# A two-block model: the latents' norm moved from their projection into the scan, with the projection's weight loads

**Profiler page.** The page is one execution under the profiler, slowest core; times in us unless marked ns, Lnnn a source line. Parts: engine busy times, 40 slices in busy tenths (PEclk is TensorE's granted clock), DMA queues, the critical chain, the costliest instruction groups (busy, mean ns, idle before and its releaser), DMA issues. The chain is left out here.

```text
span 3108.6 us, 32433 instructions
## 1 busy us (share of the span) xinstructions
PE 2678.0 (86%) x11370; PEld 1817.1 (58%) x11370; DVE 1900.2 (61%) x3882; ACT 1276.5 (41%) x2760; POOL 670.3 (22%) x638
## 2 busy tenths in 40 slices
PE   6997777898888877799999998898997786899997
PEld 6974657334444332255555554797784355678886
DVE  5767736767777677777777776555645554433323
ACT  2213423544444354555566554443243253222221
POOL 2320000443443443434443444000000100000000
PEclk9996788999999999999999999899996998999999
DMA  5950014999999999999999999454220001123321
GB/s 202 326 189 1 1 71 146 414 418 402 420 421 417 409 411 421 418 407 418 419 413 417 411 419 409 150 184 136 90 68 3 36 1 68 68 97 101 100 97 61
DMA packets 131107, 750.80 MB, mean 242 GB/s; under 512 B 17296, under 2 KB 17824, under 8 KB 64624
## 3 DMA queue, kind: packets, MB, share of 16 engines
q0 software_dynamic: 81824, 575.43, 45.5%
q1 hardware_dynamic: 49120, 173.30, 16.2%
HBM read 746.57 MB, written 2.10 MB: 241 GB/s over the span
## 5 line engine op out<-in xcount | busy, mean ns | idle before, releaser
L1568 PE MATMUL peer_y<-rows,diag 128*128 128x512 f32 x2048 | 997.7, 614 | 174.5 <-ACT diag L1548 163.2
L1522 DVE CUSTOM_DVE_ANT_0 rows<-rows,hidden 128x1024 f32<-128x1024 f32 x512 | 627.6, 1226 | 373.3 <-DMA rows<-in_peer_table,experts 369.8
L1509 POOL DMA_INDIRECT rows<-in_peer_table,experts x512 | 589.9, 1152 | 1035.5 <-PE peer_y L1568 790.8
L1568 PEld LDWEIGHTS peer_y<-rows,diag 128*128 128x128 f32 x2048 | 363.4, 192 | 590.1 <-ACT diag L1548 296.9
L1545 ACT ACTIVATE hid<-hid 128x1 f32<-128x1 f32 x512 | 102.7, 201 | 542.8 <-DVE hid L1522 536.4
L2022 DVE TENSOR_TENSOR piece_w_low<-piece_raw,piece_w_high 128x1024 fp32r<-128x1024 f32 x132 | 160.9, 1223 | 102.2 <-ACT piece_w_high L2017 102.2
L1548 ACT ACTIVATE diag<-ident,hid 128x128 f32<-128x128 f32 x512 | 205.6, 402 | 16.7
L2017 ACT ACTIVATE piece_w_high<-piece_raw 128x1024 fp32r<-128x1024 f32 x132 | 138.6, 1052 | 108.7 <-PE u_bank L151 77.6
L2144 DVE TENSOR_TENSOR silu<-silu,u_bank 128x256 f32<-128x256 f32 (+1 forms) x44 | 24.4, 555 | 227.8 <-PE u_bank L151 227.8
L1546 ACT ACTIVATE hid<-hid,gates 128x1 f32<-128x1 f32 x512 | 150.8, 295 | 16.6
L409 ACT ACTIVATE proj_w_high<-proj_raw 128x1024 fp32r<-128x1024 f32 (+2 forms) x57 | 57.7, 1014 | 229.3 <-PE proj_bank L151 229.3
(11 more groups left out here) (502 smaller groups left out, 5849.5 us busy)
## 6 DMA issues: line engine op xcount, KB each, us to landing
ada<-in_w_ada POOLq DMA_DIRECT2D x96, 384.0 KB, 5.0
piece_raw<-in_ffn_w_gate SPq DMA_DIRECT2D x44, 512.0 KB, 3.5
piece_raw<-in_ffn_w_up SPq DMA_DIRECT2D x44, 512.0 KB, 4.4
piece_raw<-in_ffn_w_down SPq DMA_DIRECT2D x44, 512.0 KB, 3.5
query_raw<-in_peer_w_query SPq DMA_DIRECT2D x32, 512.0 KB, 6.3
early_raw<-in_ffn_w_gate SPq DMA_DIRECT2D x22, 512.0 KB
early_raw<-in_ffn_w_up SPq DMA_DIRECT2D x22, 512.0 KB
early_raw<-in_ffn_w_down SPq DMA_DIRECT2D x22, 512.0 KB
```

Source lines behind the costliest of these rows:

```text
L1509: pool.indirect_dma_start(self.rows[:, b, :], None, self.table, bass.IndirectOffsetOnAxis(ap=self.experts[:, unit % self.SETS, n % TOPK:n ...
L1522: dve.tensor_tensor_reduce(out=self.rows[:, b, 0:D], in0=self.rows[:, b, 0:D], in1=self.hidden[:, tile, :], scale=1.0, scalar=0.0, op0=ALU ...
L1568: last = pe.matmul(self.y[self.bank(tile)][:, c * BANK:(c + 1) * BANK], self.diag[:, b, :], self.rows[:, b, D + c * BANK:D + (c + 1) * BAN ...
```

**Starting point.**

| what | us |
|---|---|
| median of 3 runs | 3113.13 (3107.24 to 3114.97) |
| profiled execution, its own time | 3110.44 |
| its span in the trace | 3108.6 |
| TensorE busy | 2678.0 (86%) |
| VectorE busy | 1900.2 (61%) |
| ScalarE busy | 1276.5 (41%) |
| mean granted clock of TensorE | 0.937 |

**Computes.**

```python
def rmsnorm_2(x, w):
    xf = x.astype(jnp.float32)
    y = xf * lax.rsqrt(jnp.mean(xf * xf, axis=-1, keepdims=True) + EPS)
    return (y * w.astype(jnp.float32)).astype(x.dtype)

def hybrid_mixer(h, positions, w_in, ...):
    proj = h @ w_in
    z, xs, Bm, Cm, dt_raw, cq, ckv, k_rope_raw = jnp.split(proj, IN_SPLITS, axis=-1)
    ...
    y = ssd_chunked(xh, dt.reshape(b, S, SSD_GROUPS, SSD_HPG), A.reshape(SSD_GROUPS, SSD_HPG), ...)
    ...
    q = (rmsnorm_2(cq, q_norm_w) @ w_uq).reshape(b, S, MLA_HEADS, QK_DIM)
    kv = (rmsnorm_2(ckv, kv_norm_w) @ w_ukv).reshape(b, S, MLA_HEADS, QK_NOPE + V_HEAD)
    ...
    attn = mla_causal_attention(q_nope, q_rope, k_nope, k_rope, v)
    y_mla = rmsnorm_2(attn, mla_norm_w)
    return jnp.concatenate([y_ssd, y_mla], axis=-1) @ w_out
```

**Change tried.** The eight squares of the latents move from `mla_projection` into `ssd_prepare`, behind the exponentials of the first eight heads. The mean, EPS and the reciprocal follow there on VectorE, ahead of the last step of the decays. The square root is ScalarE's first instruction in `ssd_chunks`, and VectorE scales a tile's two parts in each chunk. The loads of two of the three weights, the norm's weights and the rotation's table are issued by SyncE in `ssd_chunks`, the two weights into memory of `conv` and the tables that the scan no longer reads; only `w_v` is loaded in `mla_projection`. The attention's output buffer moves to the end of the memory.

```diff
@@ -103,6 +103,7 @@
 
 
 NAMES = {}
+LIMIT = 229344
 
 
 def numbered(name):
@@ -2305,7 +2306,11 @@
         project(core, feat, weights, moves, beside, beside_dve, before_moves, beside_act)
 
 
+LATENT_PARTS = ((0, QL), (QL, QL + KVL))
+
+
 def ssd_prepare(core, t, dram, m):
+
 
     nc = core.nc
     XB = 8
@@ -2315,6 +2320,8 @@
         a_last = sbuf(nc, ctx, "a_last", [P, TT, SH])
         a_tok = sbuf(nc, ctx, "a_tok", [P, TT, 2, SH])
         to_end = sbuf(nc, ctx, "to_end", [P, TT, SH])
+        sq = sbuf(nc, ctx, "lat_sq", [P, QL])
+        squared = core.sem("lat_squared")
         bank = [psum(nc, ctx, f"prep_bank{i}", [P, BANK]) for i in range(4)]
         row_bank = [psum(nc, ctx, f"row_bank{i}", [P, TT, P]) for i in range(2)]
         small = psum(nc, ctx, "prep_small", [P, TT, 2, SH])
@@ -2393,6 +2400,10 @@
                 if r >= 1:
                     masked(dve, r - 1)
             masked(dve, SH - 1)
+            dve.wait_ge(squared, 2 * TT)
+            for part, (lo, hi) in enumerate(LATENT_PARTS):
+                link(dve.tensor_scalar(m.lat_ss[:, part, :], m.lat_ss[:, part, :], 1.0 / (hi - lo), EPS, ALU.mult, ALU.add))
+            link(dve.reciprocal(m.lat_ss[:, :, :], m.lat_ss[:, :, :]))
             dve.wait_ge(rows_used, SH)
             dve.tensor_tensor(to_end[:, :, :], a_last[:, :, :], a_tok[:, :, 1, :], ALU.subtract).then_inc(ends, 1)
             dve.wait_ge(ends_exp, 1)
@@ -2418,6 +2429,13 @@
             for r in range(SH):
                 act.wait_ge(rows_used, r + 1)
                 act.activation(m.between[:, r, :, :], m.between[:, r, :, :], ACT.Exp).then_inc(exps, 1)
+                if r < 2 * TT:
+                    tile, part = r // 2, r % 2
+                    lo, hi = LATENT_PARTS[part]
+                    if r:
+                        act.wait_ge(squared, r)
+                    act.activation(sq[:, 0:hi - lo], m.latent[:, tile, lo:hi], ACT.Square,
+                                   accum_out=m.lat_ss[:, part, tile:tile + 1]).then_inc(squared, 1)
                 if r >= 6:
                     move(act, r - 6)
             act.wait_ge(ends, 1)
@@ -2425,7 +2443,7 @@
             act.activation(to_end[:, :, :], to_end[:, :, :], ACT.Exp).then_inc(ends_exp, 1)
 
 
-def ssd_chunks(core, t, dram, m):
+def ssd_chunks(core, t, dram, m, a):
 
     nc = core.nc
     G = HPG * SHD
@@ -2437,7 +2455,15 @@
         s_bank = psum(nc, ctx, "state_bank", [P, D])
         diag_done, carry_done, state_done, state_ready, y_used, carry_used = [
             core.sem(f"chunk_{n}") for n in ("diag", "carry", "state", "state_ready", "y_used", "carry_used")]
+        rstd = core.sem("lat_rstd")
         block = ctx.enter_context(nc.Block(no_gpsimd_drain=True))
+
+        @block.sync
+        def _(sp):
+            sp.dma_start(a.w_q[:, :, :], dram["w_uq_2"]).then_inc(a.loads, 16)
+            sp.dma_start(a.w_k[:, :, :], dram["w_uk"]).then_inc(a.loads, 16)
+            sp.dma_start(a.lat_norm[:, :], dram["latent_norm"]).then_inc(a.loads, 16)
+            sp.dma_start(a.turn[NOPE:QKD, :], dram["rope_turn2"]).then_inc(a.loads, 16)
 
         @block.tensor
         def _(pe):
@@ -2466,6 +2492,7 @@
 
         @block.scalar
         def _(act):
+            act.activation(m.lat_ss[:, :, :], m.lat_ss[:, :, :], ACT.Sqrt).then_inc(rstd, 1)
             for tile in range(TT):
                 act.activation(m.z[:, tile, :], m.z[:, tile, :], ACT.Silu)
 
@@ -2491,6 +2518,9 @@
                         link(dve.tensor_tensor(by_head(new), by_head(old),
                                                m.e_last[:, c, :].unsqueeze(2).broadcast_to([P, SH, SHD]), ALU.mult))
                         dve.tensor_tensor(new, new, s_bank[:, :], ALU.add).then_inc(state_ready, 1)
+                dve.wait_ge(rstd, 1)
+                for part, (lo, hi) in enumerate(LATENT_PARTS):
+                    dve.tensor_scalar(m.latent[:, c, lo:hi], m.latent[:, c, lo:hi], m.lat_ss[:, part, c:c + 1], None, ALU.mult)
                 dve.wait_ge(diag_done, c + 1)
                 y = m.y[:, c, :]
                 link(dve.tensor_tensor(by_head(y), by_head(m.x_tok[:, c, :]),
@@ -2513,19 +2543,13 @@
     QK3, KV2 = QL // P, KVL // P
     R = slice(NOPE, QKD)
     with ExitStack() as ctx:
-        w_q = sbuf(nc, ctx, "w_q", [P, MH, QK3 * QKD])
-        w_k = sbuf(nc, ctx, "w_k", [P, MH, KV2 * NOPE])
+        w_q, w_k, lat_norm, turn = a.w_q, a.w_k, a.lat_norm, a.turn
         w_v = sbuf(nc, ctx, "w_v", [P, 2, KV2, BANK])
-        lat_norm = sbuf(nc, ctx, "lat_norm", [P, QK3 + KV2])
-        turn = sbuf(nc, ctx, "turn2", [P, ROPE])
-        sq = sbuf(nc, ctx, "lat_sq", [P, QL])
-        ss = sbuf(nc, ctx, "lat_ss", [P, 2, TT])
         lat_t = sbuf(nc, ctx, "lat_t", [P, QK3 + KV2, T])
         swung = sbuf(nc, ctx, "swung2", [P, 2, T])
         bank = [psum(nc, ctx, f"mla_bank{i}", [P, BANK]) for i in range(8)]
-        loads, squared, ms_ready, rstd, scaled, turned, moved, projected, proj_moved = [
-            core.sem(f"mla_{n}") for n in ("loads", "squared", "ms", "rstd", "scaled", "turned", "moved", "projected",
-                                           "proj_moved")]
+        v_in, turned, moved, projected, proj_moved = [
+            core.sem(f"mla_{n}") for n in ("v_in", "turned", "moved", "projected", "proj_moved")]
         rot_done, swung_done, rotated, k_copied = [core.sem(f"mla_{n}") for n in ("rot_done", "swung", "rotated", "k_copied")]
         block = ctx.enter_context(nc.Block())
         NB = QK3 + KV2
@@ -2535,25 +2559,11 @@
 
         @block.sync
         def _(sp):
-            sp.dma_start(w_q[:, :, :], dram["w_uq_2"]).then_inc(loads, 16)
-            sp.dma_start(w_k[:, :, :], dram["w_uk"]).then_inc(loads, 16)
-            sp.dma_start(w_v[:, :, :, :], dram["w_uv"]).then_inc(loads, 16)
-            sp.dma_start(lat_norm[:, :], dram["latent_norm"]).then_inc(loads, 16)
-            sp.dma_start(turn[R, :], dram["rope_turn2"]).then_inc(loads, 16)
+            sp.dma_start(w_v[:, :, :, :], dram["w_uv"]).then_inc(v_in, 16)
 
         @block.scalar
         def _(act):
-            n = 0
-            for part, (lo, hi) in enumerate(((0, QL), (QL, QL + KVL))):
-                for tile in range(TT):
-                    if n:
-                        act.wait_ge(squared, n)
-                    n += 1
-                    act.activation(sq[:, 0:hi - lo], m.latent[:, tile, lo:hi], ACT.Square,
-                                   accum_out=ss[:, part, tile:tile + 1]).then_inc(squared, 1)
-            act.wait_ge(ms_ready, 1)
-            act.activation(ss[:, :, :], ss[:, :, :], ACT.Sqrt).then_inc(rstd, 1)
-            act.wait_ge(loads, 80)
+            act.wait_ge(a.loads, 64)
             for f in range(NB):
                 act.wait_ge(turned, f + 1)
                 act.activation(lat_t[:, f, :], bank[f][:, :], ACT.Copy, scale=lat_norm[:, f:f + 1]).then_inc(moved, 1)
@@ -2570,16 +2580,6 @@
         def _(dve):
             chain = core.chain(dve, "dve_step")
             link = chain.link
-            dve.wait_ge(squared, 2 * TT)
-            link(dve.tensor_scalar(ss[:, 0, :], ss[:, 0, :], 1.0 / QL, EPS, ALU.mult, ALU.add))
-            link(dve.tensor_scalar(ss[:, 1, :], ss[:, 1, :], 1.0 / KVL, EPS, ALU.mult, ALU.add))
-            dve.reciprocal(ss[:, :, :], ss[:, :, :]).then_inc(ms_ready, 1)
-            dve.wait_ge(rstd, 1)
-            for tile in range(TT):
-                for part, (lo, hi) in enumerate(((0, QL), (QL, QL + KVL))):
-                    dve.tensor_scalar(m.latent[:, tile, lo:hi], m.latent[:, tile, lo:hi], ss[:, part, tile:tile + 1],
-                                      None, ALU.mult).then_inc(scaled, 1)
-
             for n in range(MH + 1):
                 ap = m.k_rope[R, :] if n == 0 else a.q[R, n - 1, :]
                 dve.wait_ge(rot_done, n + 1)
@@ -2600,13 +2600,12 @@
 
         @block.tensor
         def _(pe):
-            pe.wait_ge(scaled, 2 * TT)
             for f in range(NB):
                 for tile in range(TT):
                     last = pe.transpose(bank[f][:, tile * P:(tile + 1) * P], m.latent[:, tile, f * P:(f + 1) * P],
                                         t.ident[:, :])
                 last.then_inc(turned, 1)
-            pe.wait_ge(loads, 80)
+            pe.wait_ge(a.loads, 64)
 
             def rotate(n):
                 if n >= 1:
@@ -2631,6 +2630,8 @@
                         last = pe.matmul(b[0:NOPE, :], w_k[:, i, k * NOPE:(k + 1) * NOPE], lat_t[:, QK3 + k, :],
                                          start=(k == 0), stop=(k == KV2 - 1))
                 else:
+                    if i + c == 0:
+                        pe.wait_ge(v_in, 16)
                     for k in range(KV2):
                         last = pe.matmul(b[:, :], lat_t[:, QK3 + k, i * P:(i + 1) * P], w_v[:, c, k, :],
                                          start=(k == 0), stop=(k == KV2 - 1))
@@ -2848,6 +2849,11 @@
         m.cos = sbuf(nc, outer, "cos2", [P, T])
```

(14 more changed lines are left out.)

**Estimate beforehand.** VectorE was taken to pace the scan, and a serial chain before TensorE's first transpose to hold the projection's start. 8.78 - 1.85 - 0.6 = 6.3 us earlier than 3113.13 us gave 3107 us, range 3101 to 3113.

**Effect.** The kernel needs nearly the same time, 0.19% less.

| what | kernel before | changed kernel |
|---|---|---|
| median | 3112.09 us (12 runs, 3103.53 to 3117.37) | 3105.05 us (12 runs, 3098.58 to 3112.23) |
| ratio, 95% interval | | 0.9981 (0.9972 to 0.9990): 5.9 us less (3.1 to 8.7) |
| profiled execution: its own time, its span | 3110.44, 3108.6 us | 3111.36, 3109.6 us |

What follows compares the result with a forecast made beforehand.

Steps and rivals of the forecast that it cites:

- The head: Start of the latents' projection: the serial chain of squares, root and scalings before TensorE's first transpose goes, 8.78 us less.
- Six scalings paid in the scan: Scan: scalings of chunks 1 to 3 join VectorE's path, 1.85 us more; chunk 0's fit into a 2.46 us wait.
- Three small steps in the preparing stage: Preparing stage: three small steps on VectorE add 0.6 us.
- The eight squares hide: Preparing stage: squares of 0.7 us each on ScalarE, idle there 21.7 of 44 us, hide, with no table load.
- The weights' loads hide before as after: Projection: TensorE never waits for the loads, ScalarE's wait ends about with the first transposes; no time charged.
- The clock, worth 1 us at most: Stretch 2441 to 2447 us: granted clock 0.69 may rise with the pause before it halved, worth 1 us at most.
- The forecast's slower case: Stretch 2560 to 2640 us: TensorE's clock at 0.62, not 0.81, takes 15 us more, about 3122 us; slower given 0.03.

**Why the prediction was right.**

The forecast was 3107 us, 6.3 us less, a change of under 0.3%. Measured were 3105.05 us and a ratio of 0.9981 (0.9972 to 0.9990), and in a second comparison 0.9974 (0.9964 to 0.9984), whose interval reaches a little beyond 0.3% less. **The main cause is that the serial head left the start of the latents' projection, together with the weights' loads that stood beside it**: squares, root with its table load, and scalings stood before TensorE's first transpose there, and the loads landed 9.9 us into the stage of the kernel before. The transposes began 8.80 us after the stage's start before, and 0.05 us after it in the changed kernel. From the start of the preparing stage to the second group of query matmuls the traces have 116.60 us before and 110.05 and 109.74 in two traces of the changed kernel.

Point by point:

- **The head, 8.78 us off.** Right: 8.75 in the trace.
- **Six scalings paid in the scan, 1.85 us; chunk 0's free.** Right: with the scalings put back into the projection, preparing stage and scan together took 93.22 us, and 95.08 with them, 1.86 more. The three later pairs account for it, at 0.60 us each. Chunk 0's pair fell into a wait of VectorE for TensorE, which was 1.23 to 1.94 us long in the three traces with that pair and 1.89 to 2.46 us in the four without it.
- **Three small steps in the preparing stage, 0.6 us.** Right on VectorE (0.64 us), but less of it reached the total: preparing stage and scan together took 92.87 and 92.90 us in the two traces without the steps, and 93.22 us in both traces that have them but no scalings in the scan, 0.33 us more. The forecast's sum charged about 0.3 us too much here, and the traces gained 6.55 us where it had 6.3.
- **The eight squares hide.** Right, though ScalarE was freer than the forecast had it: it was busy 13.45 of the 44 us from 2350 to 2394 before, so idle 30.5; the forecast's 21.7 of 44 us are only what it waited ahead of the exponentials. VectorE's rhythm in the preparing stage is the same, 1.70 us for one of the scan's 16 heads in the first part and 3.05 in the later one.
- **The weights' loads hide before as after.** Right of both kernels, but the reason given was the weak step: that TensorE never waits for the loads and ScalarE's wait for them ends about with the first transposes. It held only because the head stood over them. With the norm moved and the loads left at the projection's start, ScalarE's first copy waited for them until 9.54 us into the stage, the first query matmul came after 14.49 us instead of 14.87, and the kernel was 4.7 us slower than before (1.9 to 7.5). With the loads moved alone the ratio was 1.0004 (0.9994 to 1.0015). So neither half gains anything by itself: the two waits lay side by side, 8.8 us of computing and 9.9 us of loading (the last load was issued at 2434.30, 2.0 us into the stage, and took 7.9 us to land), and only taking away both shortens the stage. The forecast priced the move of the loads at nothing, and without it there is no gain.
- **The clock, worth 1 us at most.** The size was right for this change: 6.07 us from the first transpose to the first query matmul before, 6.05 and 5.80 in the changed kernel, at a granted clock of 0.70, 0.68 and 0.74. The reason given, a shorter pause ahead of it, did not decide: after a pause of 13.52 us the query matmuls ran at full clock, and with the scalings back in the projection, after one of 7.36 us, the transposes ran at 0.50 and the query matmuls at 0.77, which cost 3.8 us in one of its traces and 4.0 in the other. Why that kernel gets the clock later is not settled.

The forecast's slower case was that shifted stage edges change when the clock is granted, with the loss in the stretch from 2560 to 2640 us. It did not come with this change: TensorE's 49.4 us there ran at 0.81 before, and its 49.5 us in the same stretch of the changed kernel at 0.81 too. But shifts of this kind are real: the query matmuls took 2.9 us longer in the kernel with the norm moved and the loads left in the projection, and the kernel with the scalings back in the projection lost 3.8 us to the clock, against 6.55 us that this change gained.

The Trainium skill ("TensorE: Matmul & The Clock Gate", Part 1: The HAM clock gate) says that the slow clock is the default and activity releases it. The runs agree in kind: after 8.68 us without a matmul, while waiting for the loads, the clock stood at 0.50, and the same 18 matmuls took 10.88 us instead of 7.97. The page also says that the number of slow matmuls changes from run to run of one kernel. Here two traces of each of two kernels had these matmuls within 0.2 us (7.96 and 7.96 in the changed kernel, 10.61 and 10.78 with the scalings back), while the six microseconds of the scan in which the clock rises had 0.86 in one trace of the changed kernel and 0.98 in the other.

Left open: the comparisons of whole runs (5.9 and 8.1 us less, with intervals of 3 us to each side) can't tell 6.5 from 7; that the gain is 6.55 us rests on the stage's start times.

**What to carry to other kernels.**

When a stage begins with a wait, ask what else ends within a microsecond or two of it. Here the first transpose came at 8.8 us and the weights landed at 9.9: moving only the loads gained nothing, and moving only the computing lost time. Work put into an earlier stage is free only in the gaps of the engine that paces it: squares on ScalarE, busy 13.45 of 44 us there, cost nothing that shows; scalings on VectorE, where it ran without a gap, cost what they last. Where the gain is less than the scatter of whole runs, compare start times within the trace from a mark ahead of the change.

**What the runs showed of the hardware.**

- TensorE's clock is a cost of its own in small shifts: a kernel that delays its transposes by 2.6 us had 1.2 GHz from the first transpose to the first query matmul (0.50 over 7.21 us, after a pause of 7.36 us), while the changed kernel had 0.68 after a pause of 4.48 us and the kernel before 0.70 after one of 13.52 us.
- The stages ahead of the change, the same in all kernels, ended anywhere between 2338.00 and 2346.15 us in seven traces, a scatter larger than the gain.
- Loading 1.7 MB during the scan took nothing from it: 36.53, 36.81 and 36.83 us with the loads (and without the scalings), 37.11 in the kernel before.
